# First two tiles of a decoder step: input rows on five semaphores and rounded ahead of the second weight slot, the second tile's remainder products last, idle products before and behind the first row

## The chip, the core and the metric

The kernel is one program on one core of a Trainium2 chip. The metric is device time in microseconds (us), the median of several executions. TensorE (PE in the rows, PEld for its weight loads) multiplies into PSUM, which the code calls ps; VectorE (DVE), ScalarE (ACT) and GpSimd (POOL) work beside it; SyncE (SP) issues most of the DMAs. Each engine runs its own instructions in order and waits on semaphores for the others.

## The reference: what is computed

A two-layer decoder trunk for a prompt of 512 tokens and 8 sample tokens, together T = 520 columns, at a width of 1024. The first layer mixes by a short convolution and a gated linear attention, the second by a forgetting attention over cached pages and a convolution module; each has a SwiGLU feed-forward layer behind it. The change concerns the first matrix product, the input projection of the first layer:

```python
def _mixer_ab(x, conv_prev, gla_s0, p):
    w_in, conv_w, w_gate2, b_gate, norm_g, w_out = p
    bg, cg, hv, q, k, v, g, r = _split(x @ w_in, AB_SPLITS)
    ...
```

Here `x` is 520 x 1024 and `w_in` is 1024 x 3088. The last 16 columns, `r`, are the low-rank gate.

## The kernel before

**Products.** All weights stream through four slots of 128 x 1024 (`raw`), one slot for each output tile of 128 columns. For accuracy each float32 operand is split in two: a rounded part (`wh`, `xh`) and the remainder (`wl`, `xl`). A product is then three: xh times wh, xl times wh, xh times wl. The helper `three` issues them for one of the eight rows k of 128 channels, each in two halves of 260 columns: six matmuls for a row, 48 for a tile of the first projection. There are 24 tiles in it (`ab_in`), then seven more products of the same kind with about 150 slots.

**Who makes the parts.** ScalarE rounds `raw` to `wh` (in `rounded`, or by hand for the first slot, in two halves) and `x` to `xh` (`split_rows`). GpSimd subtracts to `wl` (`rest`). VectorE subtracts to `xl` (`rest_rows`). `wh` and `wl` have two places each, so slot n + 2 is rounded when TensorE has counted up `slot_used` behind tile n. `w_rounded` tells GpSimd that a slot is rounded, `w_rest` tells TensorE (and SP, for the next load into `raw`) that its remainder is there.

**The start.** SP issues, in one queue: half of slot 0, row 0 of x, the other half, row 1, rows 2 and 3, rows 4 and 5, rows 6 and 7, slot 1, the parameters, slots 2 and 3, constants and states. Rows 2 and 3 have the semaphore `x_in[2]`; the two DMAs of rows 4 to 7 share `x_in[3]`, and row 4 waits for both. ScalarE's loop rounds rows 0 to 4 as they come, then, inside the loop, slot 1 (`if k == 4: rounded(16, 1, 1, KD)`), then rows 5 to 7. GpSimd takes the remainder of slot 1 when it is rounded.

TensorE's loop over tiles is `product`, its inner function `body`. For tile 0 it waits row by row for `x_split`, which VectorE counts up behind each `xl`. For tile 1 it waits for `w_rest`, that is for slot 1's remainder, before its first matmul. Behind tile 1 come the 48 matmuls of the gate's low-rank columns (`gate_rows`), and then the other tiles in order.

**VectorE's first work** is to clear `q_wide` (128 x 272, read much later by the page products) and two small tiles.

Of the kernel before, what the change touches and what calls it, by code (L numbers as in the profile page):

```python
# [11 lines left out]
ACT = mybir.ActivationFunctionType  # L12
AX = mybir.AxisListType.X

P = 128
D = 1024
KD = D // P
TP = 512
TS = 8
T = TP + TS  # L20
# [49 lines left out]
def bass_hybrid_step(nc, A, O):  # L70
    with ExitStack() as ctx:
        base = (nc.sbuf_base + 31) // 32 * 32

        def at(name, shape, offset, dt=F32):
            return nc.alloc_sbuf_tensor_at(name, shape, dt, offset=base + offset)

        def sem(name):
            return ctx.enter_context(nc.semaphore(name))
# [3 lines left out]
        x = at("x", [P, KD, T], 0)  # L82
# [5 lines left out]
        raw = at("raw", [P, RAW, SLOT], o_w)  # L88
        wh = at("wh", [P, SPLIT, SLOT], o_w + RAW * SLOT * 4, F32R)
        wl = at("wl", [P, SPLIT, SLOT], o_w + (RAW + SPLIT) * SLOT * 4, F32R)  # L90
# [26 lines left out]
        q_wide = keep("q_wide", [P, 2, 4 * 34])  # L117
# [105 lines left out]
        ps = ctx.enter_context(nc.psum_tensor("ps", [P, 8, 512], F32))  # L223

        x_in = [sem(f"x_in{i}") for i in range(4)]
        par_in = sem("par_in")
        con_in = sem("con_in")
        state_in = sem("state_in")  # L230
        w_landed = [sem(f"w_landed{i}") for i in range(RAW)]
        w_rounded = sem("w_rounded")
        w_rest = sem("w_rest")
# [37 lines left out]
        w_first_hi, w_first_lo, wr_rounded, wr_rest = (sem(n) for n in ("w_first_hi", "w_first_lo", "wr_rounded", "wr_rest"))  # L271
# [47 lines left out]
        def _(sp):  # L319
# [14 lines left out]
                sp.dma_start(x[:, h:h + 1, :], A["xt"][:, h:h + 1, :]).then_inc(x_in[h], 16)  # L334
            sp.dma_start(x[:, 2:4, :], A["xt"][:, 2:4, :]).then_inc(x_in[2], 16)
            sp.dma_start(x[:, 4:6, :], A["xt"][:, 4:6, :]).then_inc(x_in[3], 16)
            sp.dma_start(x[:, 6:8, :], A["xt"][:, 6:8, :]).then_inc(x_in[3], 16)
            weight_slot("ab_in", 0, 1, first=True)
            sp.dma_start(par[:], A["params"]).then_inc(par_in, 16)
            sp.sem_inc(w_landed[0], 16)  # L340
# [88 lines left out]
        def _(act):  # L429
# [8 lines left out]
            def rounded(i4, n, j, b):  # L438
                act.wait_ge(w_landed[j], i4)
                act.wait_ge(slot_used, n + 1)  # L440
                nc.scalar.activation(wh[:, j % SPLIT, 0:b * P], raw[:, j, 0:b * P], ACT.Copy).then_inc(w_rounded, 1)  # L441
# [195 lines left out]
            for k in range(KD):  # L637
                if k < 2:
                    act.wait_ge(w_first_in[k], 16)
                    nc.scalar.activation(wh[:, 0, 512 * k:512 * k + 512], raw[:, 0, 512 * k:512 * k + 512], ACT.Copy)\  # L640
                        .then_inc(w_first_hi, 1)
                act.wait_ge(x_in[min(k, 2 + k // 4)], 16 if k < 4 else 32)
                split_rows(xh, x[:, k, :], k)
                if k == 4:
                    rounded(16, 1, 1, KD)
            act.wait_ge(par_in, 16)
            a = PARAM_AT["w_r"]
            nc.scalar.activation(wr_hi[:], par[:, a:a + 240], ACT.Copy).then_inc(wr_rounded, 1)
# [277 lines left out]
        def _(pool):  # L926
# [81 lines left out]
                                        wh[:, 0, 512 * h:512 * h + 512].bitcast(F32), ALU.subtract).then_inc(w_first_lo, 1)  # L1008
            pool.wait_ge(w_first_lo, 2)
            pool.sem_inc(w_rest, 1)  # L1010
            pool.sem_inc(w_rounded, 1)
            rest(1, 1, KD)
            def zero_attn(i):

# [38 lines left out]
            n, step = CF_TAPS, 2  # L1053
            while n > 1:
# [4 lines left out]
                n, step = n - half, step + 1  # L1059
# [20 lines left out]
        def _(pe):  # L1080
            pe.sem_inc(slot_used, SPLIT)
            pe.sem_inc(pages_free, 4)

            def rows_of(t):
                return [t[:, k, :] for k in range(t.shape[1])]

# [2 lines left out]
            ab_rows = (rows_of(mh_ab), rows_of(ml_ab))  # L1089
            cd_rows = (rows_of(fox_hi) + rows_of(conv_hi), rows_of(fox_lo) + rows_of(conv_lo))  # L1090

            def three(out, slot, k, block_at, hi, lo, start, stop, end=T):

                for w, rows, a, z in ((wh, hi, True, False), (wh, lo, False, False), (wl, hi, False, True)):
                    for h in range(2):
                        mm = nc.tensor.matmul(out[h], w[:, slot, block_at * P:block_at * P + P],  # L1096
                                              rows[k][:, HT * h:end if h else HT], start=start and a, stop=stop and z)
                return mm

            def product(name, split=None, idx=None, ln=None, rows=x_rows, order=range(KD), behind_tile=None, behind_body=None,  # L1100
                        behind_slot=None, inside=None):


                s, slots, t, _ = PH[name]
                hi, lo = rows
                end = T if ln is None else TX

                def body(i, first_slots=False, behind=None):
                    for j in range(4):
                        n = s + i * 4 + j  # L1110
                        first_weights = name == "ab_in" and first_slots and j == 0
                        if first_weights:
                            pe.wait_ge(w_first_lo, 1)
                        else:
                            pe.wait_ge(w_rest, n + 1)
                        if name in BLOCKS:
                            par2, tile, first, lastk = j // 2, t // 2 + i, j % 2 == 0, j % 2 == 1
                            if first:
                                pe.wait_ge(acc_free[par2], tile + 1)

                            pe.wait_ge(hid_split, (0 if name == "f0_out" else KF) + (HALF_KF if first else KF) + 1)
                            out = [ps[:, 2 * par2 + h, 0:HT] for h in range(2)]
                            for k in range(HALF_KF):
                                kk = k + (0 if first else HALF_KF)
                                mm = three(out, j % 2, kk, k, *hid_rows, first and k == 0, lastk and k == HALF_KF - 1)
                            mm.then_inc(slot_used, 1)
                        else:
                            pe.wait_ge(acc_free[j % 2], t // 2 + i * 2 + j // 2 + 1)
                            out = [ps[:, 2 * (j % 2) + h, 0:end - HT if h else HT] for h in range(2)]
                            for nth, k in enumerate(order):  # L1130
                                if first_weights and k == 4:
                                    pe.wait_ge(w_first_lo, 2)
                                if first_slots and j == 0:
                                    if ln is not None and k == 0:
                                        pe.wait_ge(gb_split, LN_OF[ln] + 1)
                                    pe.wait_ge(x_split, split + nth + 1)
                                mm = three(out, j % 2, k, k, hi, lo, nth == 0, nth == KD - 1, end)
                                if nth == KD - 1:
                                    mm.then_inc(slot_used, 1)
                                if first_slots and j == 3 and k == 3 and ln is not None:  # L1140
                                    square_sums(ln)
                            if first_slots and j == 0 and ln is not None:
                                mean_sums(ln)
                            if first_slots and j == 1 and behind_slot:
                                behind_slot()
                            if behind:
                                behind(j)

                start = 0
                if split is not None:  # L1150
                    body(0, True)
                    start = 1
                if behind_body:
                    behind_body(0)
                    for i in range(1, slots // 4):
                        body(i, behind=lambda j, i=i: inside(i, j))
                        behind_body(i)
                    return
                if behind_tile:
                    for i in range(1, slots // 4):  # L1160
                        body(i, behind=lambda j, i=i: behind_tile(i, j))
                    return
                if idx is not None:
                    half = slots // 8
                    if start < half:
                        with pe.Fori(start, half) as i:
                            body(i)
                    pe.wait_ge(ln_first, 1)
                    for h in range(2):
                        mm = nc.tensor.matmul(ps[:, 4 + h, 0:HT], ones, rstd[:, HT * h:HT * h + HT], start=True, stop=True)  # L1170
                    mm.then_inc(ln_guess, 1)
                    start = half
                with pe.Fori(start, slots // 4) as i:
                    body(i)
# [518 lines left out]
        def _(dve):  # L1693
            own = [0]
            V = nc.vector
# [253 lines left out]
                with dve.Fori(KD + 1, 22) as m:  # L1949
                    pair(m)  # L1950

            V.memset(q_wide[:], 0.0)
            link(V.memset(qblk[:], 0.0))
            link(V.memset(small_b[:], 0.0))
            rest_rows(x_rows, 0)
# [1 line left out]
            a = PARAM_AT["w_r"]  # L1957
# [311 lines left out]
            for h2 in range(2):  # L2269
                r = slice(64 * h2, 64 * h2 + 64)  # L2270
# [16 lines left out]
            z, e, lf, t4, t5 = (frow[i][:] for i in range(5))  # L2287
# [243 lines left out]
            for h2 in range(2):  # L2531
                r = slice(64 * h2, 64 * h2 + 64)
# [192 lines left out]
```

## Time and profile before

| | us |
|---|---|
| median of 3 runs | 1362.45 (1360.49 to 1362.71) |
| span of the profiled execution, first to last instruction | 1358.6 |
| TensorE busy with matmuls | 1320.2 (97%) |
| VectorE, ScalarE, GpSimd busy | 783.9, 453.0, 538.4 |

The profile gives the span of its one execution and no device time of its own beside it. The median stands 3.85 us above that span: what the device time holds before the first and behind the last instruction, and the difference from run to run (the three runs lie 2.2 us apart). TensorE is busy nearly always; a stretch in which it waits shows as idle time of PE and PEld with the instruction that released it.

### The profile page before, as it was taken

Reading aid. Unit: us, or ns where it says so; the run is one execution under the profiler, and the core shown is the slowest. Engines: PE = TensorE matmul, PEld = TensorE weight load, DVE = VectorE, ACT = ScalarE, POOL = GpSimd, SP = SyncE. Lnnn points to the kernel's source line nnn. Section 1 sums busy time; section 2 is a strip of 40 time slices with the busy share of each in tenths; the row PEclk is TensorE's granted clock in tenths of the full one; section 3 lists DMA queues with packets and bytes.
Section 4 is the critical chain, followed back from the end, with each engine's and each line's share of the span. In section 5 each row is a group of like instructions: output and inputs, shape, how many; then the busy total and the mean of one; then the engine's idle time right before and its main releaser. Section 6 shows DMA issues by size and latency. Waiting matters only on the chain.

```text
span 1358.6 us, 28532 instructions
## 1 busy us (share of the span) xinstructions
PE 1320.2 (97%) x11630; PEld 1254.9 (92%) x11630; DVE 783.9 (58%) x1012; ACT 453.0 (33%) x602; POOL 538.4 (40%) x240
## 2 busy tenths in 40 slices
PE   7999999999999999999999989899999999999996
PEld 7999999999999999999989964379999999999996
DVE  2266774787655552232888968747687544540045
ACT  3332133443333322221434235544433333221122
POOL 2343332355666555343200001013365655564351
PEclk9999999999999999999999999999999999999998
DMA  6232231323333332322599989943222333232201
GB/s 252 63 94 63 79 95 51 85 77 111 80 95 95 93 115 89 104 79 62 208 328 308 326 283 404 382 188 89 84 82 88 93 93 93 89 116 86 96 33 63
DMA packets 84572, 180.47 MB, mean 133 GB/s; under 512 B 25993, under 2 KB 26122, under 8 KB 83986
## 3 DMA queue, kind: packets, MB, share of 16 engines
q1 hardware_dynamic: 83810, 175.50, 39.5%
q0 software_dynamic: 688, 3.92, 0.9%
q8 instruction: 54, 0.88, 0.3%
q14 instruction: 20, 0.16, 0.0%
HBM read 173.33 MB, written 6.05 MB: 132 GB/s over the span
## 4 chain that ended last, share of the span: by engine, by line
PE 89%; DVE 4%; SPq 3%; DMA 2%; ACT 1%; issue 1%; ACTq 0%; DVEq 0%
PE ps L1096 79%; SPq L383 2%; PE ps L1508 2%; DMA pages<-in_cache_v 1%; PE ps L1245 1%; DMA raw<-in_w_ab_in 1%; PE ps L1605 0%; PE ps L1349 0%; ACT x L558 0%; PE ps L1384 0%; DVE gcum L1970 0%; DVE gla_s L2156 0%; DVE pj L2556 0%; PE ps L1626 0%; SPq L373 0%
## 5 line engine op out<-in xcount | busy, mean ns | idle before, releaser
L929 POOL TENSOR_TENSOR wl<-raw,wh 128x1024 fp32r<-128x1024 f32 (+1 forms) x163 | 450.1, 2762 | 519.3 <-ACT wh L441 519.2
L1096 PE MATMUL ps<-xh,wh 128*128 128x260 f32 x2112 | 435.0, 287 | 11.2 <-DVE xl L1886 8.9
L1096 PE MATMUL ps<-xl,wh 128*128 128x260 f32 x2112 | 429.2, 284 | 0.0
L1096 PE MATMUL ps<-xh,wl 128*128 128x260 f32 x2112 | 428.9, 284 | 0.0
L441 ACT ACTIVATE wh<-raw 128x1024 fp32r<-128x1024 f32 (+1 forms) x179 | 200.0, 1117 | 537.5 <-PE ps L1096 536.6
L1096 PEld LDWEIGHTS ps<-xh,wh 128*128 128x128 f32 x2112 | 330.3, 190 | 18.0 <-issue 7.1
L1096 PEld LDWEIGHTS ps<-xl,wh 128*128 128x128 f32 x2112 | 330.0, 190 | 0.0
L1096 PEld LDWEIGHTS ps<-xh,wl 128*128 128x128 f32 x2112 | 329.1, 190 | 0.0
L1096 PE MATMUL ps<-hh,wh 128*128 128x260 f32 x704 | 142.1, 283 | 0.0
L1096 PE MATMUL ps<-hh,wl 128*128 128x260 f32 x704 | 141.5, 282 | 0.0
L1096 PE MATMUL ps<-hl,wh 128*128 128x260 f32 x704 | 141.3, 282 | 0.0
L1914 DVE SCALAR_TENSOR_TENSOR hid_t<-hid_t,wgb,gate_t 128x520 f32<-128x520 f32 x42 | 113.4, 2701 | 2.3 <-ACT gate_t L594 0.9
L1848 DVE COPY wgb<-ps 128x2 f32<-128x2 f32 x88 | 13.9, 158 | 169.5 <-PE ps L1096 169.4
L1096 PEld LDWEIGHTS ps<-hl,wh 128*128 128x128 f32 x704 | 108.6, 188 | 0.0
L1096 PEld LDWEIGHTS ps<-hh,wh 128*128 128x128 f32 x704 | 108.4, 188 | 0.1
L1096 PEld LDWEIGHTS ps<-hh,wl 128*128 128x128 f32 x704 | 108.3, 188 | 0.0
L2359 DVE SCALAR_TENSOR_TENSOR pj<-upad_flat,par,pj 128x512 f32<-128x512 f32 x120 | 83.8, 743 | 0.6
L984 POOL TENSOR_TENSOR hl<-hid_t,hh 128x520 f32 (+1 forms) x42 | 56.5, 1344 | 59.6 <-ACT hh L598 59.6
L598 ACT ACTIVATE hh<-hid_t 128x520 fp32r<-128x520 f32 (+1 forms) x42 | 26.8, 639 | 146.6 <-DVE hid_t L1914 146.6
L1730 DVE SCALAR_TENSOR_TENSOR x<-x,ps 128x520 f32<-128x520 f32 x8 | 5.6, 696 | 97.1 <-PE ps L1096 97.1
L1768 DVE SCALAR_TENSOR_TENSOR x<-x,ps 128x520 f32<-128x520 f32 x8 | 5.6, 696 | 84.1 <-PE ps L1096 84.1
L1712 DVE COPY pj<-ps 128x520 f32<-128x520 f32 (+1 forms) x24 | 16.7, 697 | 57.5 <-PE ps L1096 57.5
(362 smaller groups left out, 1465.7 us busy)
## 6 DMA issues: line engine op xcount, KB each, us to landing
raw<-in_w_f_in SPq DMA_DIRECT2D x88, 512.0 KB, 3.6
pages<-in_cache_kt SPq DMA_DIRECT2D x128, 256.0 KB, 4.3
pages<-in_cache_v SPq DMA_DIRECT2D x128, 256.0 KB, 4.7
raw<-in_w_f_out SPq DMA_DIRECT2D x32, 704.0 KB, 4.1
raw<-in_w_ab_in SPq DMA_DIRECT2D x23, 512.0 KB, 3.5
raw<-in_w_cd_in SPq DMA_DIRECT2D x20, 512.0 KB, 5.5
raw<-in_w_ab_out SPq DMA_DIRECT2D x8, 512.0 KB, 3.6
raw<-in_w_cd_out SPq DMA_DIRECT2D x8, 512.0 KB, 6.8
```

Source lines behind the costliest of these rows:

```text
L383: sp.dma_start(pages[:, s, g, :], cache[bass.ds(ids[4 * s + g], 1)].rearrange("o p n -> p (o n)"))\
L441: nc.scalar.activation(wh[:, j % SPLIT, 0:b * P], raw[:, j, 0:b * P], ACT.Copy).then_inc(w_rounded, 1)
L598: nc.scalar.activation(hh[:, bass.ds(m, 1), :].rearrange("p o n -> p (o n)"), (up_0 if first else hid_t)[:], ACT.Copy)\
L929: nc.gpsimd.tensor_tensor(wl[:, j % SPLIT, 0:b * P], raw[:, j, 0:b * P], wh[:, j % SPLIT, 0:b * P].bitcast(F32), ALU.subtract).then_inc(w_ ...
L984: nc.gpsimd.tensor_tensor(hl[:, bass.ds(m, 1), :].rearrange("p o n -> p (o n)"), src[:], hh[:, bass.ds(m, 1), :].rearrange("p o n -> p (o ...
L1096: mm = nc.tensor.matmul(out[h], w[:, slot, block_at * P:block_at * P + P], rows[k][:, HT * h:end if h else HT], start=start and a, stop=st ...
L1245: mm = nc.tensor.matmul(out, rows, rows.rearrange("p (n b) -> p n b", b=2 * half)[:, :, half:], start=True, stop=True)
L1508: mm = nc.tensor.matmul(ps[32 * g:32 * g + 32, 5 + 2 * (b // 4), P * s:P * s + P], q_wide[:, two, 32 * pair:32 * pair + 32], pages[:, s, g ...
L1712: V.tensor_copy(dst[:, bass.ds(m, 1), :].rearrange("p o (h n) -> p (o h) n", h=2), acc(j))\
L1848: V.tensor_copy(wgb[:, at, :], ps[:, 2 * j + 1, HT:HT + 2]).then_inc(wgb_ready, 1)
L1914: V.scalar_tensor_tensor(out=up[:], in0=up[:], scalar=wgb[:, at, 1:2], in1=gate[:], op0=ALU.add, op1=ALU.mult)\
L2359: ins = V.scalar_tensor_tensor(out=out, in0=upad[:, t, j:j + TP], scalar=wd[:, t, j:j + 1], in1=out, op0=ALU.mult, op1=ALU.add)
```

## The change

x gets a fifth semaphore, so that rows 4 and 5 no longer wait for rows 6 and 7. ScalarE rounds slot 1 behind all eight rows of x. GpSimd waits for that rounding by `w_first_hi` and counts `w_rounded` up by two itself. TensorE starts tile 1 when slot 1 is rounded, goes through the first two terms of all eight rows, and takes the third term (with `wl`) of all rows last, behind the wait for `w_rest`. `idle_products` are float32 matmuls of the cleared `q_wide` into bank 7 of PSUM, which nothing reads: five ahead of the first row, two behind it. The DMAs and their order stay as they were.

```diff
-        x_in = [sem(f"x_in{i}") for i in range(4)]
+        x_in = [sem(f"x_in{i}") for i in range(5)]
+        warm = sem("warm")
...
-            sp.dma_start(x[:, 6:8, :], A["xt"][:, 6:8, :]).then_inc(x_in[3], 16)
+            sp.dma_start(x[:, 6:8, :], A["xt"][:, 6:8, :]).then_inc(x_in[4], 16)
...
-                act.wait_ge(x_in[min(k, 2 + k // 4)], 16 if k < 4 else 32)
+                act.wait_ge(x_in[k if k < 2 else 1 + k // 2], 16)
                 split_rows(xh, x[:, k, :], k)
-                if k == 4:
-                    rounded(16, 1, 1, KD)
+            act.wait_ge(w_landed[1], 16)
+            nc.scalar.activation(wh[:, 1, 0:KD * P], raw[:, 1, 0:KD * P], ACT.Copy).then_inc(w_first_hi, 1)
...
-            pool.sem_inc(w_rounded, 1)
+            pool.wait_ge(w_first_hi, 3)
+            pool.sem_inc(w_rounded, 2)
             rest(1, 1, KD)
...
+            def idle_products(count):
+
+                for _ in range(count):
+                    nc.tensor.matmul(ps[:, 7, 0:264], q_wide[:, 0, 0:P], q_wide[:].rearrange("p a n -> p (a n)")[:, 0:264], start=True, stop=True)
+
+            pe.wait_ge(warm, 1)
+            idle_products(5)
...
-            def three(out, slot, k, block_at, hi, lo, start, stop, end=T):
-
-                for w, rows, a, z in ((wh, hi, True, False), (wh, lo, False, False), (wl, hi, False, True)):
+            def three(out, slot, k, block_at, hi, lo, start, stop, end=T, terms=(0, 1, 2)):
+
+                for term in terms:
+                    w, rows, a, z = ((wh, hi, True, False), (wh, lo, False, False), (wl, hi, False, True))[term]
...
+                        rests_last = name == "ab_in" and first_slots and j == 1
                         if first_weights:
                             pe.wait_ge(w_first_lo, 1)
+                        elif rests_last:
+                            pe.wait_ge(w_first_hi, 3)
                         else:
                             pe.wait_ge(w_rest, n + 1)
...
-                                mm = three(out, j % 2, k, k, hi, lo, nth == 0, nth == KD - 1, end)
+                                mm = three(out, j % 2, k, k, hi, lo, nth == 0, nth == KD - 1, end, (0, 1) if rests_last else (0, 1, 2))
+                                if first_weights and k == 0:
+                                    idle_products(2)
+                                if rests_last and nth == KD - 1:
+                                    pe.wait_ge(w_rest, n + 1)
+                                    for r in range(KD):
+                                        mm = three(out, j % 2, r, r, hi, lo, False, r == KD - 1, end, (2,))
...
-            V.memset(q_wide[:], 0.0)
+            V.memset(q_wide[:], 0.0).then_inc(warm, 1)
```

ScalarE's order at the start, before: the rows of x with one rounding of a whole slot (`wh<-raw 128x1024`) among them.

```order
L640 ACTIVATE wh<-raw 128x512 [waits w_first_in1]
L488 ACTIVATE xh<-x 128x520 [waits x_in1]
L488 ACTIVATE xh<-x 128x520 [waits x_in2] x2
L488 ACTIVATE xh<-x 128x520 [waits x_in3]
L441 ACTIVATE wh<-raw 128x1024 [waits slot_used,w_landed1]
L488 ACTIVATE xh<-x 128x520 [waits x_in3] x3
L648 ACTIVATE wr_hi<-par 128x240 [waits par_in]
```

The same place in the changed kernel, where most of these lines stand one higher:

```order
L641 ACTIVATE wh<-raw 128x512 [waits w_first_in1]
L489 ACTIVATE xh<-x 128x520 [waits x_in1]
L489 ACTIVATE xh<-x 128x520 [waits x_in2] x2
L489 ACTIVATE xh<-x 128x520 [waits x_in3] x2
L489 ACTIVATE xh<-x 128x520 [waits x_in4] x2
L646 ACTIVATE wh<-raw 128x1024 [waits w_landed1]
L649 ACTIVATE wr_hi<-par 128x240 [waits par_in]
```

The rounding of slot 1 moved behind rows 5 to 7, and rows 4 and 5 wait for their own DMA alone.

TensorE's order from its first instruction in the changed kernel; before, the third to the sixth of these rows stood first and the row of tile 0 behind them followed at once:

```order
L1089 MATMUL ps<-q_wide 128x264 [waits warm]
L1089 MATMUL ps<-q_wide 128x264 x4
L1107 MATMUL ps<-xh,wh 128x260 [waits x_split,acc_free0,w_first_lo]
L1107 MATMUL ps<-xh,wh 128x260
L1107 MATMUL ps<-xl,wh 128x260 x2
L1107 MATMUL ps<-xh,wl 128x260 x2
L1089 MATMUL ps<-q_wide 128x264 x2
L1107 MATMUL ps<-xh,wh 128x260 [waits x_split]
```

Five idle products moved in ahead of row 0, two between rows 0 and 1.

TensorE's order at the start of tile 1, before:

```order
L1096 MATMUL ps<-xh,wh 128x260 [waits acc_free1,w_rest]
L1096 MATMUL ps<-xh,wh 128x260
L1096 MATMUL ps<-xl,wh 128x260 x2
L1096 MATMUL ps<-xh,wl 128x260 x2
L1096 MATMUL ps<-xh,wh 128x260 x2
```

And tile 1's start and end in the changed kernel, with the first matmul of the gate's columns behind it (L1369 is line 1349 of before):

```order
L1107 MATMUL ps<-xh,wh 128x260 [waits acc_free1,w_first_hi]
L1107 MATMUL ps<-xh,wh 128x260
L1107 MATMUL ps<-xl,wh 128x260 x2
...
L1107 MATMUL ps<-xh,wl 128x260 [waits w_rest]
L1107 MATMUL ps<-xh,wl 128x260 x15
L1369 MATMUL ps<-xh,wr_hi 128x260 [waits wr_rest]
```

The wait for the remainder moved from the first matmul of the tile to its 33rd; the number of matmuls is the same.

## Rows read from the trace of the kernel before

**Rows 1.** The page: the span and the busy time of each engine.

```profile
span 1358.6 us, 28532 instructions
PE 1320.2 (97%) x11630; PEld 1254.9 (92%) x11630; DVE 783.9 (58%) x1012; ACT 453.0 (33%) x602; POOL 538.4 (40%) x240
```

**Rows 2.** Chain that ended last, from the start: start, duration (us), what.

```profile
4.01 8.44 DMA raw<-in_w_ab_in
...
12.47 1.06 ACT wh L441
13.53 0.54 ACT xh L488
...
14.10 2.44 DVE xl L1886
...
16.58 8.22 PE ps L1096 x66
24.80 5.80 PE ps L1349 x48
```

**Rows 3.** Timeline of the start, to row 3 of tile 0.

```profile
1.14 0.28 DVE L1952 MEMSET q_wide<- 128x272 f32 x1 [1.14 <-PEq L2695]
...
5.15 0.70 DVE L1886 TENSOR_TENSOR xl<-x,xh 128x520 fp32r<-128x520 f32 x1 [3.46 <-ACT xh L488]
...
6.00 0.77 PE L1096 MATMUL ps<-xh,wh 128*128 128x260 f32 x2 [6.00 <-DVE xl L1886]
...
8.34 0.80 PE L1096 MATMUL ps<-xh,wh 128*128 128x260 f32 x2 [0.70 <-DVE xl L1886]
...
8.68 1.17 ACT L488 ACTIVATE xh<-x 128x520 fp32r<-128x520 f32 x2 [1.13 <-DMA x<-in_xt]
...
9.35 1.31 DVE L1886 TENSOR_TENSOR xl<-x,xh 128x520 fp32r<-128x520 f32 x2 [1.07 <-ACT xh L488]
...
10.11 0.80 PE L1096 MATMUL ps<-xh,wh 128*128 128x260 f32 x2
...
11.24 0.64 ACT L488 ACTIVATE xh<-x 128x520 fp32r<-128x520 f32 x1 [1.39 <-DMA x<-in_xt]
...
11.57 0.64 PE L1096 MATMUL ps<-xh,wh 128*128 128x260 f32 x2
```

**Rows 4.** The timeline further, from slot 1's rounding to the third tile's.

```profile
12.47 1.06 ACT L441 ACTIVATE wh<-raw 128x1024 fp32r<-128x1024 f32 x1 [0.60 <-DMA raw<-in_w_ab_in]
...
13.61 2.36 POOL L929 TENSOR_TENSOR wl<-raw,wh 128x1024 fp32r<-128x1024 f32 x1 [6.02 <-ACT wh L441]
13.76 0.64 PE L1096 MATMUL ps<-xh,wl 128*128 128x260 f32 x2
14.10 3.65 DVE L1886 TENSOR_TENSOR xl<-x,xh 128x520 fp32r<-128x520 f32 x3 [1.49 <-ACT xh L488]
...
16.58 0.51 PE L1096 MATMUL ps<-xh,wh 128*128 128x260 f32 x2 [2.19 <-DVE xl L1886]
...
17.02 0.31 ACT L650 ACTIVATE ident_b<-con 128x128 bf16<-128x128 f32 x1 [1.62 <-DMA con<-in_consts]
...
18.87 0.40 PE L1096 MATMUL ps<-xh,wh 128*128 128x260 f32 x2
...
20.30 2.39 POOL L929 TENSOR_TENSOR wl<-raw,wh 128x1024 fp32r<-128x1024 f32 x1 [4.33 <-ACT wh L441]
...
24.64 0.40 PE L1349 MATMUL ps<-xh,wr_hi 128*128 128x260 f32 x2
```

**Rows 5.** VectorE's line for xl: duration in ns, least, median, most.

```profile
L1886 DVE TENSOR_TENSOR xl<-x,xh x8: 686/700/2433, 5.2 to 17.1; 128x520 fp32r<-128x520 f32 x8
```

**Rows 6.** Two float32 products of 260 columns (line 1170), first and last start.

```profile
L1170 PE MATMUL ps<-rstd,con x4: 382/382/384, 1274.6 to 1275.3; 128*128 128x260 f32 x4
```

**Rows 7.** Busy time by stretch; behind the engines the granted clock, DMA share, GB/s.

```profile
8.00:10.00 2.00, 1.66 (x6) 1.37 (x6) 0.93 (x3) 1.17 (x2) 0.00 (x0) 1.00 1.00 401
808.00:810.00 2.00, 0.65 (x8) 0.00 (x0) 0.00 (x0) 0.48 (x1) 0.00 (x0) 1.00 1.03 366
812.00:813.00 1.00, 1.00 (x9) 0.17 (x2) 0.00 (x0) 0.00 (x0) 0.82 (x1) 0.50 1.03 385
817.00:818.00 1.00, 1.00 (x13) 0.38 (x16) 1.00 (x3) 0.87 (x1) 1.00 (x1) 1.00 1.05 406
```

**Rows 8.** TensorE's waits for the value pages: total, times, longest.

```profile
PE ps L1605 <- DMA pages<-in_cache_v: 8.8, 10, 2.3
```

## The prediction

> **What bounds the kernel now.** I read the page first: TensorE is busy for 1320.2 of 1358.6 us [rows 1], so time can only come from a stretch in which it waits, or in which it works slowly. The chain of waits from the start shows such a stretch: up to 16.58 it does not run over TensorE at all. It goes from the landing of slot 1 at 12.45 over ScalarE's rounding of that slot (1.06) and of row 5 (0.54) to one VectorE subtraction of 2.44, and only from there over TensorE's matmuls [rows 2]. The reader is to see that these links, not the products, date everything behind.
>
> The timeline says what happens in it. Rows 0, 1 and 2 of tile 0 start at 6.00, 8.34 and 10.11, when their xl is there, and rows 3 and 4 follow without a wait [rows 3, 4]. Then TensorE stands still for 2.19 until 16.58. VectorE's subtraction for row 5 started at 14.10, while GpSimd was at slot 1's remainder from 13.61 to 15.97; the three subtractions of rows 5 to 7 took 3.65 together [rows 4], and one of the eight took 2433 ns where the median is 700 [rows 5]. Row 5's ended at 16.54 (14.10 + 2.44), 0.57 behind GpSimd's end: nearly all of it ran when GpSimd had finished.
>
> The second thing is the pace. From row 3's first pair (11.57) to row 4's third (13.76) lie ten matmuls, 0.219 each; from 18.87 to 24.64 lie the 48 of tile 1, 0.120 each [rows 3, 4]. For 260 columns that is TensorE's 1.2 and its 2.4 GHz. The granted clock reads 1.00 even in 8 to 10 us [rows 7], so that column says nothing for the start, and I go by the pace. A row costs 1.31 at the lower level and 0.72 at the higher. The higher one came after TensorE had worked from 10.11 with no break, some time between 13.76 and 16.58.
>
> **The change, part by part.**
>
> *Fifth semaphore.* Rows 2 and 3 were taken up by ScalarE at 8.68, right at their landing; row 4 at 11.24, when rows 4 to 7 had all landed [rows 3]. These are DMAs of equal size in one queue, so rows 4 and 5 land about half way, at 9.96 (between 8.68 and 11.24 in any case). ScalarE is free then (9.85), so row 4's xh runs from 9.96 to 10.6, row 5's to 11.25.
>
> *Rows ahead of slot 1.* Rows 6 and 7 follow at 11.25 to 12.5, at 0.64 a row, and slot 1, landed at 12.45, is rounded from 12.5 to 13.6; before it was done at 13.53. So slot 1 loses 0.1. VectorE's four subtractions, at 0.70, run from 10.66 to 13.46. GpSimd begins at 13.7 and ends at 16.05 (2.36). Row 7's subtraction begins at 12.76, 0.9 ahead of GpSimd, so the collision of row 5 goes away. Should x land later, slot 1's rounding waits behind it and GpSimd with it.
>
> *Remainder last in tile 1.* Without it tile 1 would wait until 16.05 for `w_rest`. With it the tile can begin at 13.6 and needs the remainder only after 32 matmuls. Behind the wait stand the 16 last matmuls, the gate's 48 and all of TensorE's work; it costs nothing as long as GpSimd ends before them.
>
> *Idle products.* The trace has float32 products of 260 columns: two of them are four records that start 0.233 apart, so 0.47 a product at 2.4 GHz [rows 6], twice that, 0.94, at 1.2. The five start when `q_wide` is cleared (1.14 + 0.28, so about 1.47) and end at 6.2 at the lower level: 0.2 behind row 0's old start of 6.00 [rows 3]. The two behind row 0 take 0.94 to 1.9 and run into row 1's old start of 8.34 by up to 1. Neither delay lasts: row 2's xl is not there before 10.05, and TensorE is through row 1 by then if the clock has risen. The cover is thus the wait for x; without it the seven would cost 3.3 to 6.6. What they do to the clock is the unknown. No row shows products of zeros, but the nearest one bears on it: around 812 us, after a wait for pages, TensorE worked on float32 products at a granted 0.50 and was back at 1.00 by 817 [rows 7]. So float32 work brings the clock back, and here it begins at 1.47 and hardly stops.
>
> *The sum with the higher clock from row 2 on.* Row 2 starts at 10.11 as before, then a row each 0.72, with each xl there just in time (11.36, 12.06, 12.76, 13.46): row 3 at 10.83, row 4 at 11.55, row 5 at 12.27, row 6 at 12.99, row 7 at 13.71, tile 1 at 14.45. Slot 1 is rounded by then. The 32 matmuls end at 18.3, GpSimd's 16.05 is 2.2 earlier, and tile 1 ends at 20.2 after 5.77. Before it began at 18.87 and ended at 24.64 [rows 4]: **4.4 us** are gained.
>
> *The sum with the lower clock until 14.8* (between 13.76 and 16.58, as before). Row 0 runs 6.2 to 7.5, the two products to 9.4, then rows at 1.31: 1 to 10.7, 2 to 12.0, 3 to 13.3, 4 to 14.65; rows 5 to 7 at 0.72 end at 16.85. Gain 2.0. Each row behind row 2 that runs at 1.2 costs 0.59. I take the first sum: it is the nearer to the row at 817, where float32 work brought the clock back, and here such work stands ahead of and among the rows that ran slowly.
>
> The Trainium skill, "TensorE: Matmul & The Clock Gate", section "What's actually happening", says that the clock's gate does not start afresh with a kernel, so that the first fast matmul comes at another place from run to run. By that rule the gain would lie anywhere between these two sums, execution by execution; no run here shows it yet.
>
> *Does the gain last?* Slot 2 needs ScalarE, which waits for the constants until 17.02 in either kernel; rounding (1.06) and remainder (2.39) are done at 21.2, and tile 2 begins at 20.2 + 5.8 = 26.0. So the new late piece has 4.8 to spare. Slots 4 and on are loaded when remainders are done, which come earlier too. From tile 2 on TensorE sets the pace, and what waits there for GpSimd, ScalarE or VectorE starts from TensorE's own products, so all of it moves by 4.4.
>
> Against the profiled execution the sum gives a span of 1358.6 - 4.4 = 1354.2; against the median, which lies 3.85 higher, 1362.45 - 4.4 = **1358.0**.
>
> **The rivals.**
>
> 1. *The clock does not come early.* The idle products keep TensorE occupied but the higher level is granted as late as before. For it: no row shows such work at the start. Gain 2.0: 1360.5, within 0.2% (2.7 us, about what a measurement of this kernel can tell from no change).
>
> 2. *The page stretch takes or gives.* Between 810 and 817 the clock was at 0.50 after the pages had kept TensorE waiting (8.8 in ten waits) [rows 7, 8]. At most 7 us at half speed cost 3.5; about 3, since not all of it is work. Everything ahead of it moves by 4.4, so this fall may be missing (1355.0) or there may be a second one (1361.0). Against: the waits for pages move along with TensorE's work.
>
> 3. *Slower: the clock is lost in the first two tiles.* With rows at 0.72 and x arriving every 1.3 to 1.8, TensorE has gaps that it filled with slow rows before. Should it stay at 1.2 through tile 1, row 7 ends at 18.6 (14.65 + 3 x 1.31) and tile 1, at 0.219, at 29.1: 4.5 slower, 1366.9. It breaks even if the higher level comes after the third matmul of tile 1 (18.58 + 0.219 n + 0.120 (48 - n) = 24.64 at n = 3), about 19.2. Against: from row 2 on there is no gap left, and before a stretch without gaps from 10.11 ended at 2.4 GHz by 16.58.
>
> 4. *It does nothing.* If rows 4 to 7 land only together at 11.24 the old order of landing holds; xl of row 4 then comes at 12.6 and row 7 at 14.7, so tile 1 starts at 15.4 and 3.4 are still gained. Nothing at all is left only if something behind tile 1 waits for a time and not for TensorE; I found none.
>
> **How the numbers follow.** Forecast (gain 3.4 to 5, 1357.4 to 1359.0) 0.66; late clock 0.14; a second fall at the pages 0.07; none there 0.08; slower 0.03; nothing 0.02. Faster by over 0.2%: 0.66 + 0.08 less 0.02 for noise, 0.72; within 0.2%: 0.14 + 0.07 + 0.02 + 0.02, less 0.01 that end slower, 0.24; slower 0.04. The range from 1355.2 to 1360.8 holds the forecast and the late clock and leaves out most of both page cases and the slower one.
>
> **What would show it.** Right: xh of rows 4 and 5 near 10; no VectorE subtraction of 2.4; GpSimd's first whole slot ending near 16; pairs 0.24 apart from row 2 or 3 on; the gate's columns at about 20.2. Wrong: pairs still 0.43 apart at 13; a wait of TensorE's 33rd matmul of tile 1 on GpSimd; row 1 much behind 9; a second stretch of 0.50 in the page stretch.

## The result and the profile after

The changed kernel takes 1355.28 us (median of 5 runs, 1352.92 to 1355.89) against 1362.03 before (5 runs, 1360.49 to 1362.71): ratio 0.9949, interval 0.9939 to 0.9960, so by the ratio 6.9 us gained (5.4 to 8.3). I had forecast 4.4. The profiled execution is the fastest of its five (1352.92; 1.8 us above its span); by its span (1358.6 + 1.8) that of before was among its fastest too. So of the 3.85 between the median and the span of before, 1.8 is what the device time holds beyond the span, and about 2 is by how much this execution was faster than the median.

The page of the changed kernel, span and busy time:

```profile
span 1351.1 us, 28559 instructions
PE 1320.2 (98%) x11644; PEld 1253.8 (93%) x11644; DVE 784.9 (58%) x1012; ACT 453.0 (34%) x602; POOL 538.7 (40%) x240
```

TensorE is busy for as long as before [rows 1], with 14 more records for the seven idle products; the span is 7.5 shorter. Its chain of waits from the start (start, duration, what):

```profile
2.12 4.82 DMA x<-in_xt
...
6.95 0.65 ACT xh L489
...
7.63 1.20 DVE xl L1906
...
8.87 11.21 PE ps L1107 x90
20.09 5.83 PE ps L1369 x48
```

Where slot 1's landing, its rounding and a subtraction of 2.44 led to 16.58 [rows 2], now row 1 of x leads to 8.87, and from there TensorE sets the date. The gate's columns follow at 20.09 in place of 24.80. Its timeline, from the idle products on:

```profile
1.48 4.77 PE L1089 MATMUL ps<-q_wide 128*128 128x264 f32 x10 [1.48 <-DVE q_wide L1972]
...
6.31 0.66 PE L1107 MATMUL ps<-xh,wh 128*128 128x260 f32 x2
...
7.29 1.05 PE L1089 MATMUL ps<-q_wide 128*128 128x264 f32 x4
...
8.25 3.72 ACT L489 ACTIVATE xh<-x 128x520 fp32r<-128x520 f32 x6 [0.66 <-DMA x<-in_xt]
...
8.87 0.52 PE L1107 MATMUL ps<-xh,wh 128*128 128x260 f32 x2 [0.54 <-DVE xl L1906]
...
12.05 1.06 ACT L646 ACTIVATE wh<-raw 128x1024 fp32r<-128x1024 f32 x1
...
13.30 2.40 POOL L930 TENSOR_TENSOR wl<-raw,wh 128x1024 fp32r<-128x1024 f32 x1 [5.03 <-POOLq L1013]
...
13.44 2.52 DVE L1978 TENSOR_TENSOR wr_lo<-par,wr_hi 128x240 fp32r<-128x240 f32 x1 [0.65 <-ACT wr_hi L649]
...
18.01 2.07 PE L1107 MATMUL ps<-xh,wl 128*128 128x260 f32 x16
```

Five products took 4.77, and the two behind row 0 took 1.05: the pace doubled at about 6.5, within row 0. Row 0 starts 0.3 and row 1 0.5 later than before (6.31 and 8.87 against 6.00 and 8.34 [rows 3]), row 2 at 9.7, 0.4 earlier. All of rows 2 to 7 follow without a wait, GpSimd ends at 15.70, and tile 1 takes up its remainder at 18.01. The collision has moved to `wr_lo`, 2.52 where it had 0.40, and nobody waits for that. VectorE's xl no longer has a 2433 in it [rows 5]; the 1193 is row 1's, which met GpSimd's second half of slot 0:

```profile
L1906 DVE TENSOR_TENSOR xl<-x,xh x8: 693/700/1193, 5.5 to 12.1; 128x520 fp32r<-128x520 f32 x8
```

So the start gained 4.7 (24.80 - 20.09). The float32 sums behind the layers, once their first and once their last start, tell where the rest came from:

```profile
L1221 PE MATMUL ps<-rstd,con x12: 380/382/383, 253.7 to 950.7; 128*128 128x260 f32 x12
```

The same line of before:

```profile
L1201 PE MATMUL ps<-rstd,con x12: 382/382/383, 258.5 to 957.1; 128*128 128x260 f32 x12
```

4.8 at the first, 6.4 at the last: 1.6 came between 254 and 951, and 1.1 more behind it (7.5 in the span). In between lies the page stretch, the products with the cached pages from about 800 to 900. The changed kernel's granted clock there (the number behind the five engines):

```profile
803.00:806.00 3.00, 1.18 (x12) 0.27 (x16) 0.00 (x0) 0.77 (x2) 0.00 (x0) 0.91 1.04 394
806.00:809.00 3.00, 3.00 (x14) 1.01 (x16) 0.00 (x0) 0.09 (x1) 1.87 (x1) 0.52 1.03 390
```

It stood at 0.50 for some 3.4 (2 x 0.09 x 3 + 2 x 0.48 x 3), where before had 6.8 (0.83 over 800 to 820; rows 7 hold a part of it: [rows 7]). What was open: is the 2 to 3 beyond the 4.7 a part of the change, or the luck of two executions?

### The profile page after: what moved, and what is told of

It reads as the page before. It is cut to its first block, busy times and chain, and to the rows that moved or that the text cites. A ratio compares the mean times of both kernels' runs of the same rounds, so it can differ in the third digit from the quotient of the medians.

```text
span 1351.1 us, 28559 instructions
## 1 busy us (share of the span) xinstructions
PE 1320.2 (98%) x11644; PEld 1253.8 (93%) x11644; DVE 784.9 (58%) x1012; ACT 453.0 (34%) x602; POOL 538.7 (40%) x240
## 4 chain that ended last, share of the span: by engine, by line
PE 89%; DVE 4%; SPq 3%; DMA 2%; ACT 1%; issue 1%; ACTq 0%; DVEq 0%
PE ps L1107 80%; PE ps L1528 2%; SPq L384 2%; DMA pages<-in_cache_v 1%; PE ps L1265 1%; PE ps L1625 1%; PE ps L1369 0%; ACT x L559 0%; DVE x L1886 0%; DMA x<-in_xt 0%; PE ps L1404 0%; PE ps L1499 0%; DVE gcum L1990 0%; DVE gla_s L2176 0%; DVE pj L2576 0%
```

## The experiments

Three theories were tested first, the first two of which can hold together. A: the start gives 4.7, and the rest is the clock at the pages and at the end, which varies. B: the first profile of before had a lucky start. C: the earlier start changes the page stretch for good. From slot_inside on, the expectations call theory B that the stall makes the clock fall although it was up, and in pages_filled theory A is that the waits for pages do.

**before_again: the kernel before, unchanged.**

> The kernel before, unchanged, once more. Theory A (the start gave 4.7 and nothing else; the rest of the 6.8 is the clock at the pages and at the end, which varies from execution to execution): the gate's columns begin at 24.6 to 25 again, the half clock in the page stretch and at the end lasts another time than 6.8 and 12.6. Theory B (the profiled execution had a lucky start: in most the clock rises only behind the stall at 14.4 to 16.6): the columns begin at 25.5 or later. Theory C (the earlier start moves the page stretch for good): 24.6 and 6.8 again. Ratio to the kernel before 1.000.

Ratio 0.9995 (0.9984 to 1.0006), but another start. Its timeline of TensorE:

```profile
13.13 0.40 PE L1096 MATMUL ps<-xh,wl 128*128 128x260 f32 x2
16.33 0.80 PE L1096 MATMUL ps<-xh,wh 128*128 128x260 f32 x2 [2.80 <-DVE xl L1886]
...
21.70 0.64 PE L1096 MATMUL ps<-xh,wh 128*128 128x260 f32 x2
22.14 0.51 PE L1096 MATMUL ps<-xl,wh 128*128 128x260 f32 x2
...
27.09 0.41 PE L1349 MATMUL ps<-xh,wr_hi 128*128 128x260 f32 x2
```

And its busy time by stretch, with the granted clock:

```profile
12.00:14.00 2.00, 1.53 (x12) 1.32 (x11) 0.50 (x2) 1.76 (x3) 0.62 (x1) 1.00 1.03 422
14.00:16.00 2.00, 0.00 (x0) 0.00 (x0) 2.00 (x1) 1.17 (x3) 1.72 (x1) 0.88 1.02 415
16.00:18.00 2.00, 1.67 (x7) 1.67 (x8) 1.82 (x4) 0.51 (x2) 0.00 (x0) 0.50 1.08 436
22.00:24.00 2.00, 2.00 (x17) 2.00 (x17) 0.00 (x0) 0.00 (x0) 2.00 (x1) 0.91 0.01 2
```

Here the pace had doubled at about 12, before the stall (the pair at 13.13 took 0.40, a slow one takes 0.64). During the stall the clock fell, and rows 5 to 7 and the first four pairs of tile 1's 24 ran at 1.2 GHz until 22: the columns begin at 27.1, 2.5 later than in the first profile. In the chain, the 66 matmuls from row 5 to the columns start as early as there (16.58) and take longer (8.22 there [rows 2]):

```profile
16.33 10.92 PE ps L1096 x66
```

In the first profile the clock had risen only inside the stall, between 13.76 and 16.58, and did not fall in it. Theory B's place came true, not its reason: the clock rose ahead of the stall and was lost in it, where B had it rise only behind. How often each start occurs, two profiles cannot say.

**after_again: the changed kernel, unchanged.**

> The changed kernel, unchanged, once more. All theories: the gate's columns begin near 20.1, ratio 0.994 to 0.997. Theory A: the half clock in the page stretch lasts another time than 3.4 (0 to 7), and the span from the gate's columns to the end differs from the first profile by 1 to 3 with it. Theory C: 3.4 again, and the same distance.

Ratio 0.9956 (0.9939 to 0.9972). The columns begin at 20.2; the page stretch is at half clock for 6.8 this time (0.83 in 800 to 820), and the distance from the columns to the end is 1334.0 where it was 1331.2 (from 19.93, where the timeline has the columns' first matmul; the chain has 20.09). That is theory A, for the rest; C falls.

**no_idle: the changed kernel without idle products.**

```diff
-            pe.wait_ge(warm, 1)
-            idle_products(5)
...
-                                if first_weights and k == 0:
-                                    idle_products(2)
...
-            V.memset(q_wide[:], 0.0).then_inc(warm, 1)
+            V.memset(q_wide[:], 0.0)
```

> The changed kernel without the seven idle products and their wait. The second sum of the prediction: rows at 1.2 GHz until about 14.8, gate's columns at 22.6, gain 2.0 from the start, ratio 0.9985. Rival (the order alone does it, since x and VectorE set the pace): columns at 20.5, gain 4, ratio 0.997. Theory B adds that the rise lies at different places, so that columns lie between 21.5 and 23.5.

Ratio 0.9968 (0.9959 to 0.9977); the columns begin at 21.2. So the idle products brought 1.0 in these profiles, and 2.2 between the medians of the two kernels measured together (1357.65 and 1355.45); the intervals of the two ratios overlap. My second sum had put the columns at 22.6: the pace doubled at about 11.7 here, earlier than the 14.8 I had assumed. The ratio is the rival's (0.997), and the columns lie between its 20.5 and the 21.5 at which theory B's range began.

**idle_only: the kernel before with the idle products alone.**

```diff
+        warm = sem("warm")
...
+            pe.wait_ge(warm, 1)
+            idle_products(5)
...
+                                if first_weights and k == 0:
+                                    idle_products(2)
...
-            V.memset(q_wide[:], 0.0)
+            V.memset(q_wide[:], 0.0).then_inc(warm, 1)
```

> The kernel before with the idle products alone. Theory A: the clock is up by row 1, but VectorE's subtraction of row 5 still stands behind GpSimd until 16.5, so the gate's columns begin at 24.5 and nothing is gained: ratio 1.000. Rival (the clock alone is the gain): columns at 22, ratio 0.998. Theory B: columns at 24.5, but a median 1 to 2 better than that of the kernel before, whose clock is late in most executions: ratio 0.999.

Ratio 1.0003 (0.9991 to 1.0016). By 6.1 the pace is the fast one, and all of it is lost again. The chain and the clock:

```profile
13.91 2.43 DVE xl L1897
...
16.39 10.90 PE ps L1105 x66
27.29 5.83 PE ps L1360 x48
```

```profile
14.00:16.00 2.00, 0.00 (x0) 0.00 (x0) 2.00 (x1) 1.22 (x3) 1.77 (x1) 0.88 1.04 420
18.00:20.00 2.00, 2.00 (x11) 2.00 (x10) 0.00 (x0) 0.00 (x0) 0.00 (x0) 0.50 0.97 401
```

The place that theories A and B gave the columns (24.5) was wrong for what the prediction left out too: the stall costs its length and then the clock.

**slot_inside: the changed kernel with the collision back.**

```diff
                 split_rows(xh, x[:, k, :], k)
-            act.wait_ge(w_landed[1], 16)
-            nc.scalar.activation(wh[:, 1, 0:KD * P], raw[:, 1, 0:KD * P], ACT.Copy).then_inc(w_first_hi, 1)
+                if k == 4:
+                    act.wait_ge(w_landed[1], 16)
+                    nc.scalar.activation(wh[:, 1, 0:KD * P], raw[:, 1, 0:KD * P], ACT.Copy).then_inc(w_first_hi, 1)
```

> The changed kernel with slot 1's rounding back between rows 4 and 5 (semaphores, order of the remainder and idle products stay). GpSimd then holds VectorE's row 5 back again, to about 16. Theory B (the stall makes the clock fall although it was up): half clock from about 15 to 22, gate's columns at 26 to 27, nothing left of the gain, ratio 1.000. Rival, the prediction's own view (the stall costs its length alone): row 5 at 16.0, tile 1 from 18.3, columns at 24.1, gain 0.5 against the first profile and 3 against a kernel before whose clock falls: ratio 0.998.

Ratio 1.0003 (0.9993 to 1.0013): one line's place takes the whole gain, with every other part of the change still there. Its chain:

```profile
14.29 2.54 DVE xl L1907
...
16.87 9.77 PE ps L1108 x66
26.64 5.83 PE ps L1370 x48
```

The columns begin at 26.5, in theory B's range and 2.4 behind the rival's 24.1. Not all of that is the clock: row 5 came at 16.87 where the rival had it at 16.0, and the 66 matmuls behind it took 9.77 where they took 8.22 in the first profile of before, 1.55 more. TensorE had been idle for 4.13 here, and the clock fell only when it had taken up work again, at about 17.2:

```profile
14.00:16.00 2.00, 0.00 (x0) 0.00 (x0) 1.71 (x1) 1.60 (x4) 2.00 (x1) 1.00 1.00 406
16.00:18.00 2.00, 1.13 (x6) 1.13 (x7) 2.00 (x4) 0.51 (x2) 0.26 (x1) 0.81 1.10 443
```

**fill_stall: idle_only, with six idle products in the stall.**

```diff
-                                if first_weights and k == 0:
-                                    idle_products(2)
+                                if first_weights and k in (0, 4):
+                                    idle_products(2 if k == 0 else 6)
```

> The kernel before with the seven idle products and six more behind row 4, where TensorE waits for row 5. Theory B (TensorE's idleness in the stall lets the clock fall): no half clock between 10 and 30, columns at 24.5 to 25, 2.5 better than with the seven alone, ratio 0.998. Rival (the clock falls for another cause, such as the share of gaps before): half clock again and columns at 27, ratio 1.000.

Ratio 0.9986 (0.9976 to 0.9996). VectorE's row 5 is as late as ever, but TensorE is not idle when it waits:

```profile
13.66 2.83 PE L1088 MATMUL ps<-q_wide 128*128 128x264 f32 x12
16.70 0.51 PE L1105 MATMUL ps<-xh,wh 128*128 128x260 f32 x2 [0.20 <-DVE xl L1897]
17.04 0.41 PE L1105 MATMUL ps<-xl,wh 128*128 128x260 f32 x2
```

```profile
10.00:30.00 20.00, 18.50 (x141) 17.58 (x141) 6.48 (x8) 6.20 (x10) 7.16 (x3) 1.00 0.70 272
```

The clock stays at 1.00 from 10 to 30 and the columns begin at 24.8, 2.3 ahead of idle_only; the ratios differ by 0.0017 (2.3 us), though their intervals overlap (0.9976 to 0.9996, 0.9991 to 1.0016). The work that fills it is useless, so it is TensorE's idleness in the stall that lets the clock fall.

**slot_behind: the kernel before with the rounding of slot 1 moved, and nothing else.**

```diff
                 split_rows(xh, x[:, k, :], k)
-                if k == 4:
-                    rounded(16, 1, 1, KD)
+            rounded(16, 1, 1, KD)
```

> The kernel before with one thing changed: slot 1's rounding behind the eight rows (four semaphores, remainder waited for at tile 1's start, no idle products). Theory B (the collision is the main cost, and the fall behind it): no half clock between 14 and 30, gate's columns at 22.5 to 24, and a median 2.5 to 4 better than before, ratio 0.9975. Rival (all four parts are needed, since each closes a wait that lets the clock fall): half clock again, columns at 26 or later, ratio 1.000.

Ratio 0.9971 (0.9960 to 0.9982): 3.9 us from moving one call behind a loop. Columns at 22.6, the clock at 1.00 from 10 to 30; the chain goes over GpSimd's remainder of slot 1, the next thing to be late:

```profile
14.29 2.38 POOL wl L928
16.71 6.09 PE ps L1095 x48
22.80 5.83 PE ps L1348 x48
```

**rest_first and four_sems: the changed kernel without one of the two smaller parts.**

```diff
-                        rests_last = name == "ab_in" and first_slots and j == 1
+                        rests_last = False
```

> The changed kernel with tile 1 waiting for the remainder at its start, its terms row by row as before. GpSimd ends at 15.7 to 16.1, tile 0 at 14.1 to 14.5: TensorE waits 1.5 to 2, columns at 21.7, clock stays up; 1.5 to 2 worse than the changed kernel, ratio 0.9970. Rival (the wait is enough to let the clock fall, as the stall of 2 to 3 did): columns at 24 or later, ratio 0.999.

```diff
...
-            sp.dma_start(x[:, 6:8, :], A["xt"][:, 6:8, :]).then_inc(x_in[4], 16)
+            sp.dma_start(x[:, 6:8, :], A["xt"][:, 6:8, :]).then_inc(x_in[3], 16)
...
-                act.wait_ge(x_in[k if k < 2 else 1 + k // 2], 16)
+                act.wait_ge(x_in[min(k, 2 + k // 4)], 16 if k < 4 else 32)
```

> The changed kernel with four semaphores, so that rows 4 and 5 wait for rows 6 and 7. Row 4's xh at 10.7 to 11.2 in place of 9.5 to 10, four subtractions behind it: tile 0 ends at 15.0, columns at 20.9; 0.5 to 1 worse than the changed kernel, ratio 0.9960. Rival (VectorE's pace hides it): no difference.

rest_first: ratio 0.9973 (0.9963 to 0.9984), columns at 21.6, 1.5 later than in the changed kernel, and TensorE's wait stands in the list:

```profile
PE ps L1107 <- POOL wl L930: 1.4, 1, 1.4
```

The wait did not let the clock fall (1.00 from 10 to 30). four_sems: ratio 0.9960 (0.9946 to 0.9973), columns at 21.4; rows 4 to 7 were taken up at 11.10, and tile 0 waited for VectorE: 1.3 later than the changed kernel, where 0.5 to 1 was expected. In time four_sems cannot be told from the changed kernel.

**after_third, and pages_filled: the changed kernel with idle products ahead of two waits for pages.**

```diff
+            idle_products(2)
             value_slot(2)
+            idle_products(3)
             value_slot(3)
```

> The changed kernel a third time, on the same chip as the two others of this call. Gate's columns at 20.1 (19.8 to 20.5), ratio 0.9950; half clock in the page stretch of another length, and the distance from the gate's columns to the end between 1331 and 1334 with it.

> The changed kernel with two and three more idle products ahead of the third and fourth pages' value products, where TensorE waits 1.3 to 2.3 twice. Theory A (that idleness makes the clock fall there for 3.4 to 6.8 in most executions): no half clock between 795 and 900, 1 to 2 better than the changed kernel in the same call, ratio 0.9940 against 0.9950. Rival (the pages set the pace there and the clock costs nothing): no difference from the changed kernel.

after_third: ratio 0.9955 (0.9942 to 0.9968), columns at 20.1; it had two falls behind 800, one near 806 and one near 895. From the columns to the end it took 1335.9, more than the 1331 to 1334 expected. pages_filled: 0.9961 (0.9948 to 0.9975), with no half clock in the page stretch at all:

```profile
800.00:820.00 20.00, 16.38 (x127) 8.30 (x127) 11.69 (x23) 7.33 (x19) 9.40 (x10) 1.00 1.03 379
```

That the idleness there makes the clock fall is not shown by it: fill_stall, whose waits for pages nothing fills, has no half clock there either, and slot_behind none before 895:

```profile
800.00:820.00 20.00, 15.27 (x180) 8.38 (x179) 11.33 (x19) 9.30 (x20) 7.87 (x7) 1.00 0.91 332
```

And the kernel is no faster than the changed one within what the runs can tell, against theory A's 1 to 2. TensorE then waited for the next pages (1.34 ahead of 812.65). Whether the pages set the pace there stays open, and no version here beats the changed kernel.

**before_third: one more profile of before.**

> The kernel before, a third profile, to see which of its two starts is the common one. Theory B: half clock for 6.8 in the early tiles and the gate's columns at 27 (as in the second profile) in more executions than not; or the clock rising inside the stall and the columns at 24.6 (as in the first). A third kind of start would mean that something else sets it as well.

A single run, and a third kind of start. The columns begin at 26.2: the pace doubled at about 13.3, the clock fell at the end of the stall (at about 16.8; TensorE took up row 5 at 16.59) and rose again at about 20, after half as long as in before_again. The chain and the granted clock:

```profile
16.59 9.74 PE ps L1096 x66
```

```profile
16.00:18.00 2.00, 1.41 (x7) 1.41 (x8) 2.00 (x4) 0.51 (x2) 0.00 (x0) 0.70 1.07 427
18.00:20.00 2.00, 2.00 (x11) 2.00 (x11) 0.07 (x1) 0.00 (x0) 0.00 (x0) 0.50 0.99 412
```

All profiles in one table: the first start of the gate's line, from there to the last start of the layer sums' line (1201 of before), and from that to the end of the span, in us.

| profile | to the gate's columns | to the last sum | to the end |
|---|---|---|---|
| before, again, third | 24.6, 27.1, 26.2 | 932.5, 932.2, 931.2 | 401.5, 400.4, 400.5 |
| changed, again, third | 19.9, 20.2, 20.1 | 930.8, 933.5, 934.4 | 400.4, 400.5, 401.5 |
| no_idle | 21.2 | 933.6 | 401.6 |
| idle_only | 27.1 | 932.7 | 400.4 |
| fill_stall | 24.8 | 931.6 | 400.4 |
| slot_inside | 26.5 | 931.2 | 400.5 |
| slot_behind | 22.6 | 932.4 | 401.5 |
| rest_first | 21.6 | 932.0 | 400.4 |
| four_sems | 21.4 | 932.5 | 401.5 |
| pages_filled | 20.3 | 931.9 | 401.5 |

The first column follows the edits. The other two vary by up to 3.6 and 1.1 in one and the same kernel, and no edit orders them. The granted clock goes with both. The five profiles with half clock for 6.8 to 7.2 between 800 and 900 have 932.5 to 934.4 in the second column, the seven with 3.6 have 930.8 to 932.7, the two with none 931.6 and 931.9: a single fall shows no price there. Where the third column is 401.5 or 401.6, the granted clock of the last 20 us is 0.66 to 0.68, where it is 400.4 or 400.5, 0.75 or 0.76. In the mean of three profiles the start gains 5.9 (26.0 - 20.1), the span 5.0. The later ratios of the changed kernel make 6.0 (after_again, 3.8 to 8.3) and 6.1 us (after_third, 4.4 to 7.9); these intervals are wide enough for the forecast 4.4 as well, and only the first (5.4 to 8.3) leaves it out.

## Why the prediction was right and where it was wrong

The range's lower end, 1355.2, lies at the measured time (1355.28; 0.9949 of 1362.03 is 1355.1), so the sum was too small. The failing step is in **the sum**: "Before it began at 18.87 and ended at 24.64". That is the start of one execution, and I took it for the start of the kernel. The half of the sum that concerns the changed kernel was right: its columns were forecast at 20.2 and came at 19.9, 20.2 and 20.1. The term "4.4 gained" measured 4.7 against that profile, 7.0 and 6.1 against two others (27.1 - 20.1 and 26.2 - 20.1), 5.9 in the mean. That the first two profiles lie 7.5 apart in their spans is in part luck, 1.7 of it from the page stretch and 1.1 from the end.

Behind it stands a price I left out. I put the collision down at its length, 2.19, and looked for the clock only in what the idle products might bring. It was in the kernel before: TensorE's idleness in the stall can let the clock fall that it had just won, and rows 5 to 7 and the start of tile 1 then run at half pace. In the three profiles of before row 5 starts at 16.58, 16.33 and 16.59, and the 66 matmuls behind it take 8.22, 10.92 and 9.74: the price left out was 0, 2.7 and 1.5. slot_inside, idle_only and fill_stall show it from three sides.

The rule of the Trainium skill that I cited ("TensorE: Matmul & The Clock Gate", "What's actually happening"), that the first fast matmul comes at another place from run to run, agrees with the traces: behind 13.8, at about 12 and at about 13.3 in three profiles of before. I applied it to the changed kernel alone and concluded that its gain would lie between 2.0 and 4.4. It bears far more on the kernel before, whose clock has a stall to fall into. The changed kernel's start lies within 0.3 in three profiles.

- *Fifth semaphore, rows ahead of slot 1*: right. Rows 2 to 7 were rounded from 8.25 to 11.97 without a gap (x landed a little earlier than before); slot 1's remainder began at 13.30 and ended at 15.70, forecast 13.7 and 16.05. The collision is gone; moving the rounding of slot 1 alone is 3.9 us of the gain. The fifth semaphore was worth 1.3 in the profile (four_sems) and could not be told from nothing in time.
- *Remainder last*: right, worth 1.5 in the profile (forecast 1.6: 16.05 - 14.45). Its wait was over 2.3 before it was needed.
- *Idle products*: they do bring the clock early, at 6.5, and cost nothing on the path; worth 1.0 to 2.2 here, which the runs cannot tell from noise, and not the 2.4 between my two sums. Alone they are worth nothing (idle_only, 1.0003).
- *Does the gain last?* Right: 4.7 at the columns, 4.8 at the first layer sum, and slot 2's remainder was done at 20.7, well before tile 2 at 25.75.
- *Rival 1* (clock late) and *rival 3* (clock lost in the first tiles) did not happen in the changed kernel; what rival 3 described happened in the kernel before. *Rival 2* (the pages): other profiles have a second fall there or none, and in the changed kernel that stretch varies by up to 3.6. *Rival 4*: no.

What stays open: how often each start of the kernel before occurs (three profiles show three), so that the agreement of their mean, 5.9, with the later ratios may be chance; what sets the falls in the page stretch and whether the pages set its pace; and why the half clock at the end lasts one of two times. None of these was tested.

## What to carry to other kernels

A stall ahead of dense matmuls is to be priced at its length and, beside it, at the clock that it may cost the matmuls behind it; a useless product in the stall tells the two apart. One profile shows one course of a start that has several, so take two or three of the kernel before the sum rests on it. And look for the late instruction that made the stall first: moving one rounding behind a loop, so that VectorE's row 5 and GpSimd no longer met, was worth 3.9 of the 6 to 7 us.

## What the runs showed of the hardware that I had not expected

When the granted clock falls is not a matter of the stall's length alone. It fell 2.0 us into a stall in before_again and idle_only (idle from 13.5, 0.88 in 14 to 16 and 0.50 from 16 on). In before_third and slot_inside, with stalls of 2.60 and 4.13, it fell 0.2 and 0.4 after TensorE had taken up work again. In the first profile of before a stall of 2.19 left it at 1.00, and in rest_first a wait of 1.4 did. Float32 products of zeros raise it and hold it (fast pace from 6.1 in idle_only; 1.00 through the filled stall). VectorE's subtraction of 240 columns took 2.52 beside GpSimd's of 1024, and 0.40 without it.
